# Sample attention with the cached values moving and four samples side by side

## The edit

The probabilities become the stationary operand: 32 columns of `ptb` (4 samples x 8 heads) against 128 moving columns of the cached values of one sample k, into the partitions 32k to 32k+31 of a new bank `ob_rows`, with a column quarter of TensorE for each k. Of the 32 rows so made, the 8 of sample k are wanted; the other 24 are products with other samples' probabilities. After both branches ScalarE copies the bank (128x256) to `ptb`, and two products against `own_rows`, a selection matrix that GpSimd makes from the identity at the start, turn it and pick the wanted rows, adding into `od`. The number of products with cached values stays 32.

```diff
+        own_rows = sb("own_rows", [P, 32])
...
+            for k in range(4):
+                eng.tensor_copy(own_rows[:, k * NH:(k + 1) * NH], ident[:, k * 40:k * 40 + NH])\
+                    .then_inc(pl.done, pl.tick())
+            eng.wait_ge(*pl.latest())
...
-                for b in range(NB):
+                if v == 0:
+                    ob = open_("ob_rows")
+                for half in range(2):
                     for t in range(2):
-                        last = v == 1 and b == NB - 1 and t == 1
-                        mm(od[:, b * NH:(b + 1) * NH], cache[:, v, 2 * b + t, P:2 * P], ptb[:, v, t * 64 + b * NH:t * 64 + (b + 1) * NH], start=False, stop=True, skip_group_check=True)\
-                            .then_inc(pe.done, pe.tick(*(["od"] if last else [])))
+                        for k in range(4):
+                            mm(ob[k * 32:(k + 1) * 32, half * P:(half + 1) * P], ptb[:, v, t * 64 + half * 32:t * 64 + (half + 1) * 32], cache[:, v, 2 * (4 * half + k) + t, P:2 * P], start=(v == 0 and half == 0 and t == 0), stop=(v == 1 and t == 1), tile_position=(0, k * 32), skip_group_check=True)\
+                                .then_inc(pe.done, pe.tick("ob_rows"))
+            eng.wait_ge(*at("ob_kept"))
+            for half in range(2):
+                mm(od[:, half * 32:(half + 1) * 32], ptb[:, 2, half * P:(half + 1) * P], own_rows[:, :], start=False, stop=True, skip_group_check=True)\
+                    .then_inc(pe.done, pe.tick("od"))
...
+            eng.wait_ge(*at("ob_rows"))
+            eng.activation(ptb[:, 2, 0:2 * P], bank("ob_rows")[:, 0:2 * P], ACT.Copy)\
+                .then_inc(ac.done, ac.tick("ob_kept", ("free", "ob_rows")))
```

## What the kernel has to compute

```python
p_s = masked_softmax(s_s, m_s)                        # selected branch
o_s = jnp.einsum('bcgrk,bcgkd->bcgrd', p_s, v_g)
p_w = masked_softmax(s_w, m_w)                        # window branch
o_w = jnp.einsum('bcgrk,bkgd->bcgrd', p_w, v_w)
return g_c[..., 0:1] * o_c + g_c[..., 1:2] * o_s + g_c[..., 2:3] * o_w
```

## Baseline

| | |
|---|---|
| median of 3 runs | 1143.71 us (1143.32 to 1145.54) |
| profiled execution | 1145.06 us, span 1143.2 us |
| mean granted TensorE clock | 0.921 of full speed |
| PE (matmul) busy | 1027.2 us, 90% |
| PEld (weight load) busy | 935.2 us, 82% |
| DVE / ACT / POOL busy | 583.7 / 390.1 / 226.8 us |
| chain that ended last | PE 72%, DVE 15%, issue 4%, POOL 4%, ACT 3% |
| cached-value products (L1104) | 64 records, 307.7 to 324.1 us |

### Profiler output for the unedited kernel

How to read it: one execution, slowest core, us unless ns; L and a number is a source line. 1 busy time by engine, 2 the same in 40 slices (tenths; PEclk the granted TensorE clock), 3 DMA queues, 4 the chain that set the end, 5 groups by cost and what they waited for, 6 DMA issues and landing times.

```text
span 1143.2 us, 21441 instructions
## 1 busy us (share of the span) xinstructions
PE 1027.2 (90%) x9148; PEld 935.2 (82%) x9148; DVE 583.7 (51%) x919; ACT 390.1 (34%) x753; POOL 226.8 (20%) x286
## 2 busy tenths in 40 slices
PE   5968899997887979999885999999999999999986
PEld 5957898875675766767563999999999999999886
DVE  5338767437147568575559455444344532231273
ACT  5324434233323234454552334223222321220531
POOL 8588651271014013000000230000000000010200
PEclk9978999989675588999996899999999999999988
DMA  7512344551020011100050222323232313322211
GB/s 214 132 42 75 113 148 142 178 163 49 1 83 2 1 38 40 38 3 2 2 116 0 88 80 89 96 83 103 79 107 76 111 65 101 102 95 81 74 38 75
DMA packets 85874, 89.39 MB, mean 78 GB/s; under 512 B 12302, under 2 KB 81108, under 8 KB 84884
## 3 DMA queue, kind: packets, MB, share of 16 engines
q1 hardware_dynamic: 78740, 65.21, 19.0%
q0 software_dynamic: 5872, 16.49, 4.5%
q10 hardware_dynamic: 1168, 6.32, 1.4%
HBM read 78.72 MB, written 11.37 MB: 79 GB/s over the span
## 4 chain that ended last, share of the span: by engine, by line
PE 72%; DVE 15%; issue 4%; POOL 4%; ACT 3%; POOLq 1%; ACTq 0%; DVEq 0%
PE psum L882 45%; PE psum L779 5%; PE psum L914 4%; PE psum L1115 2%; PE psum L1007 2%; DVE arena L2390 1%; PE psum L1186 1%; PE psum L1466 1%; PE psum L1104 1%; PE psum L1250 1%; PE psum L1159 1%; DVE w_lo L2020 1%; ACT arena L1805 1%; DVE arena L2496 1%; PE psum L1125 1%
## 5 line engine op out<-in xcount | busy, mean ns | idle before, releaser
L882 PE MATMUL psum<-x_hi,w_hi 128*128 128x260 f32 x832 | 235.6, 283 | 5.9 <-DVE w_lo L2020 5.9
L882 PE MATMUL psum<-x_lo,w_hi 128*128 128x260 f32 x832 | 236.4, 284 | 0.0
L882 PE MATMUL psum<-x_hi,w_lo 128*128 128x260 f32 x832 | 236.1, 284 | 0.0
L882 PEld LDWEIGHTS psum<-x_hi,w_hi 128*128 128x128 f32 x832 | 157.9, 190 | 6.4 <-DVE w_lo L2020 6.3
L882 PEld LDWEIGHTS psum<-x_hi,w_lo 128*128 128x128 f32 x832 | 157.5, 189 | 0.0
L882 PEld LDWEIGHTS psum<-x_lo,w_hi 128*128 128x128 f32 x832 | 156.9, 189 | 0.1
L2020 DVE TENSOR_TENSOR w_lo<-ring,w_hi 128x2048 fp32r<-128x2048 f32 (+1 forms) x42 | 94.1, 2241 | 112.9 <-ACT w_hi L1510 112.9
L1510 ACT ACTIVATE w_hi<-ring 128x2048 fp32r<-128x2048 f32 (+1 forms) x42 | 78.3, 1865 | 111.6 <-PE psum L882 109.0
L779 PE MATMUL psum<-ident,arena 128*128 128x128 f32 (+3 forms) x492 | 90.5, 323 | 23.3 <-ACT arena L1805 6.5
L882 PE MATMUL psum<-act_lo,w_hi 128*128 128x260 f32 x352 | 99.7, 283 | 0.0
L882 PE MATMUL psum<-act_hi,w_lo 128*128 128x260 f32 x352 | 99.4, 282 | 0.0
(11 more groups left out here) (415 smaller groups left out, 2132.4 us busy)
## 6 DMA issues: line engine op xcount, KB each, us to landing
ring<-in_w_gate SPq DMA_DIRECT2D x11, 1024.0 KB, 5.3
ring<-in_w_up SPq DMA_DIRECT2D x11, 1024.0 KB, 5.3
ring<-in_w_down SPq DMA_DIRECT2D x8, 1024.0 KB, 5.0
ring<-in_w_in SPq DMA_DIRECT2D x12, 512.0 KB, 5.5
rwkv_factors<-arena ACTq DMA_DIRECT2D x4, 1024.0 KB, 6.6
ring<-in_cmp_w SPq DMA_DIRECT2D x4, 1024.0 KB, 5.6
ring<-in_w_ple_gate SPq DMA_DIRECT2D x4, 1024.0 KB, 5.0
ring<-in_w_in SPq DMA_DIRECT2D x3, 1056.0 KB, 5.3
```

The lines of the kernel that those rows point to most:

```text
L882: mm(pss[h][:, 0:hi - lo], w[:, k, j * P:(j + 1) * P], x[:, k0 + k, lo:hi], start=(start and k == 0 and i == 0), stop=(stop and last))\
```

## Expected

The prediction took TensorE to bound the samples' attention: 7.6 to 9.6 us saved in both runs of records, less 1.7 us of tail and up to 0.5 us of copies, net 5.4 to 7.4; forecast 1138.0 us, range 1132 to 1143.

## Measured

Change in run time: -0.77%.

The changed kernel takes 1135.93 us (median of 4 runs, 1133.93 to 1136.54) against 1143.51 us (4 runs, 1143.02 to 1145.54) before on the same chip. The medians are 7.6 us apart; the ratio is 0.9923, with a 95% interval of 0.9911 to 0.9935, so 7.4 to 10.2 us less. In a second session it stood at 1134.34 us against 1144.73 us, ratio 0.9908 (0.9888 to 0.9928). The spans of the profiled executions, which the next table cuts up, are 1143.2 us before and 1134.8 us after.

The account below looks back on a forecast made before the run.

Parts of the forecast that it names:

- TensorE sets the time there: In the samples' attention: the last-ending chain runs through both runs of 32 cached-value records, 7.00 us each, and the softmax before.
- The pace in the quarters: In the cached-value products: four independent column quarters bring a record to 70 to 100 ns, saving 3.8 to 4.8 us a run.
- The tail: After the cached-value products: a wait, a ScalarE copy, two semaphore hops and four full-width records add 1.7 us together.
- The four GpSimd copies: Early, where GpSimd is on the chain: four small copies add up to 0.5 us.
- What the clock may take back: Following stage: if the clock rises at the same time after its fall, some 7 us more run low, costing 1 to 2 us.
- The way to the other side: In the cached-value products: quarters don't overlap, a record costs about 220 ns, tail and copies come on top, 1146 us; slower 0.06.

## Afterwards

### Why the prediction was right, and which of its terms were off

The forecast was 1138.0 us, 5.7 us less than before, from a sum of 5.4 to 7.4 us saved, with a range of 1132 to 1143 us. Measured were 1135.93 us and a ratio of 0.9923 (0.9911 to 0.9935), 7.4 to 10.2 us saved. Direction and mechanism held; the saving was put too low.

**The main cause.** Four column quarters of TensorE work side by side. At the low clock (0.50, that is 1.2 GHz) a float32 record took 213 ns before, with 128 columns loaded and 8 moving, and still takes 213 ns, with 32 loaded and 128 moving; but four start within 20 ns (308.870, 308.877, 308.883 and 308.890 us, the next four from 309.084 us), so 32 of them take 1.86 us instead of 6.92. The stretch from the samples' softmax to their finished output fell from 21.32 to 12.72 us, and to 12.75 us in a second trace; that 8.6 us is the measured outcome. With the operands swapped as in the change but all products put in one quarter, the records stood 213 ns apart again at the low clock, so the swap without the overlap makes no record faster there.

**TensorE sets the time there.** The prediction held that both runs of cached-value products lie on the chain that ends last. Right: everything after the samples' output moved up with it, and the last 549 us of the program took the same time.

**The pace in the quarters: the term that was mis-sized.** The prediction took 70 to 100 ns a record, 3.8 to 4.8 us saved a run, from a row of value products in two column halves. Measured were 58 ns and 5.06 us a run, 10.1 us in both against 7.6 to 9.6. That row, in the trace of the kernel before, was of four records: its length divided by four counts the end of the last record in, and its starts (378.934, 378.940, 379.199, 379.206) already stand in pairs. The record's own 213 ns divided by four quarters would have given 53. That the 128 moving columns set those 213 ns in the changed kernel was shown by halving them to 64: groups of four then stood 107 ns apart. That the loading of 128 columns set them before, with 8 moving, is argued and not shown: no run changed the loaded columns alone.

TensorE: Matmul & The Clock Gate in the Trainium skill, section Back-to-back issue gap, gives N / 1.2 ns from start to start at the low clock, which for 128 columns is 106.7 ns. FP8 and Floating Point Precision in the Trainium skill, section TensorE Precision Notes, states that true float32 goes through the array in four passes. With two records to a product that would be two passes a record, an estimate from these pages of 213 ns; the traces agree with 213 ns.

**The tail.** Estimated 1.7 us for the wait, the copy and four more records; measured 1.64 us, with the copy at 0.38 us against an estimate of 0.4.

**The four GpSimd copies.** Put at up to 0.5 us. They took 1.03 us in one trace and 0.57 us in the other; in the first a stall in issuing transfers shrank from 4.89 to 3.52 us and GpSimd was 0.17 us late at 60 us. Moving them to where GpSimd idles ahead of the samples' output brought no gain (ratio 0.9945 to the kernel before, 0.9920 to 0.9969), while the copies alone, without the rest of the change, stood 0.9 to 3.7 us over it. What they cost is open: in both of those kernels the runs spread over 8 to 9 us, the fastest at a mean granted clock of 0.931 or 0.932, the slowest at 0.921 or 0.920.

**What the clock may take back.** The prediction feared 1 to 2 us from more of the next stage at the low clock. The prediction's condition was a clock that stays low for as long as before; it stayed low for 20.5 us instead of 27.3. So only 2 us more of that stage ran at the low level, 8.8 us of it instead of 6.9, and the stretch from the samples' output to that stage's first masked products (the next stage's first long VectorE group) was 12.10 us against 11.95: 0.15 us. The whole stage took 1.1 us less (269.11 against 270.20), and 268.02 us in a kernel whose sample attention was the old one, so those 1.1 us can't be put down to the change.

**The way to the other side.** It said that without overlap a record costs about 220 ns, as before, and the kernel 1146 us. The record did cost 213 ns with one quarter alone, but that kernel took 1138.7 us. The price failed at the clock: it rose some 3.3 us into the first run, and the records then stood 109 ns apart. The kernel before kept its clock low over both of its runs. So beside the kernel without overlap (1138.7 us) the changed one (1134.34 us on the same chip) is 4.4 us faster and not 8.6 or more: what the overlap is worth depends on how the clock runs in the kernel that it is compared with.

**The start.** In the first trace of the changed kernel the softmax came 1.3 us later than before, in the second 1.3 us earlier. Eight traces put it between 300.8 and 305.3 us, also where the kernels were the same. In the first of the two the clock had been low for 51.2 of the first 300 us, in the second for 44.4. A single span can't be read to better than that spread.

### What to carry to other kernels

When a product moves few columns against a wide stationary operand, a record costs the same as one that moves 128 columns. Swap the operands so that the narrow one is stationary, give neighbouring products different column quarters, and pay for the unwanted rows with a small selection product: here 10.1 us saved against 1.64 us. Keep the products of different quarters next to each other in program order; grouped by quarter, only two stood side by side and a run took 3.8 us instead of 1.9, though part of it had the high clock. And look at the clock before pricing such a change: here it was low where the products stood, and without overlap it rose earlier.

### What the runs showed of the hardware

- With eight moving columns TensorE was busy 15.94 of 16.4 us and the granted clock stayed at 0.50 throughout, in the kernel before and in the one with the copies alone (low from 303.8 to 331.1 us and from 301.9 to 329.2 us). With 128 moving columns in one quarter, a record every 213 ns, the clock was low only from 303.6 to 310.4 us, and in the kernel with each quarter's products in a row only from 302.3 to 309.2 us. In the changed kernel, with four quarters at once and TensorE busy 6.86 of 7.90 us, it stayed low for 20.5 us (305.2 to 325.7). So the kernel with the operands swapped and no overlap was 6 us faster than the one before (1138.7 against 1144.73 us), and 4.9 us of that lie in the stretch of the samples, where the earlier rise of the clock accounts for them. The changed kernel's second trace shows 20.5 us at the low clock again; the others have one trace each, and why the clock rose early in two kernels and not in the rest is not shown.

These are the windows behind it, of the kernel before and of the kernel with the copies alone:

```profile
307.60:324.00 16.40, 15.94 (x73) 15.30 (x72) 0.00 (x0) 0.37 (x2) 0.00 (x0) 0.50 0.00 1
324.00:331.00 7.00, 7.00 (x36) 6.91 (x37) 3.15 (x10) 1.51 (x4) 2.92 (x2) 0.50 0.79 229
331.50:341.00 9.50, 6.93 (x71) 5.42 (x75) 7.80 (x17) 3.69 (x10) 0.00 (x0) 1.00 0.24 64
```

```profile
305.40:321.80 16.40, 15.94 (x73) 15.32 (x72) 0.00 (x0) 0.37 (x2) 0.00 (x0) 0.50 0.00 1
321.80:329.50 7.70, 7.49 (x37) 7.02 (x36) 3.78 (x13) 2.04 (x5) 2.91 (x2) 0.52 0.84 232
```

- With the products of each quarter in a row, eight records each, twelve pairs of records ran side by side in a run of 32, with four single records ahead of them and four behind, in both runs. Products of a free quarter must thus have started ahead of products that come earlier in the program, unless their order was changed between the source and the chip, which no run here shows. TensorE: Matmul & The Clock Gate in the Trainium skill, section Part 3: Packing small matmuls — row/col tiling, states that matmuls start in program order; these starts do not fit that, and the measurement decides.
- At the high clock a record of 128 moving columns in one quarter took 109 ns, at the low one 213.
